# Gated delta rule in a two-model kernel: the levels of the triangular inverse get U by transposing T, the level masks move to the product, two masks of A go

## The chip, the cores and the metric

The kernel runs on one core of a Trainium2 chip. Its engines, by the short names of the profile: PE (TensorE, matmuls, with PEld for the loads of their stationary operand), DVE (VectorE), ACT (ScalarE), POOL (GpSimd) and SP (SyncE, which only issues DMAs). Each runs its own instructions in order, and they meet through semaphores. SBUF holds 128 partitions of data; PSUM, in eight banks of 128 x 512 f32, takes what PE computes. The metric is the device time of one execution in microseconds, as the median of several.

## What is computed

The reference computes two small model blocks on 512 tokens of width 1024. The change lies in the first one's gated delta rule (4 heads of 128 columns):

```python
decay = jnp.exp(jnp.where(tri, g[..., :, None] - g[..., None, :], -jnp.inf))
k_beta = k * beta[..., None]
v_beta = v * beta[..., None]
a_kk = jnp.where(strict, jnp.einsum("bnhcd,bnhed->bnhce", k_beta, k) * decay, 0.0)
lhs = a_kk + jnp.eye(CHUNK, dtype=a_kk.dtype)
rhs = jnp.concatenate([v_beta, k_beta * jnp.exp(g)[..., None]], axis=-1)
sol = lax.linalg.triangular_solve(lhs, rhs, left_side=True, lower=True, unit_diagonal=True)
u, w = sol[..., :dv], sol[..., dv:]
a_qk = jnp.where(tri, jnp.einsum("bnhcd,bnhed->bnhce", q, k) * decay, 0.0)
# then, chunk by chunk, with the state S:
v_new = u_c - w_c @ S
o_c = q_c @ S + a_c @ v_new
S = S * gl_c + k_c.T @ v_new
```

Everything else (the projections, stick-breaking attention, a short convolution, three feed-forward parts, a state space model and a latent attention) is not touched.

## The kernel before

The kernel is written engine by engine: each engine's block has a function `delta_rule()`, and the order in which the instructions stand there is the order in which the engine runs them. It takes the reference's chunks of 64 tokens as chunks of 128 (`NCH` = 4), which gives the same result, and does the four heads (`GH` = 4) of a chunk side by side: a tile of 128 x 512 f32 is one chunk with four heads, in one PSUM bank.

The delta rule has these parts. PE first sums squares for the norms of q and k (`stats`, L689), spreads the running sums g and beta over the partitions (L705, copied to `Gb` and `Bb` by DVE, L1924) and turns them to columns (L708, L709).

Then come four chunks. PE transposes k and v (L717, L719) and multiplies k with k and k with q (L725, L727) to PSUM banks 4 and 5. DVE makes `kbg`, `kdec` and `vb` (L1944 to L1946), subtracts g of the columns from g of the rows into `stage` (L1949) and bounds the difference at zero; ACT takes the exponential (L1456), which is the decay. DVE multiplies: `aqk` is bank 5 times decay (L1956), times a mask (L1957); `akk` is bank 4 times decay (L1958), times a mask (L1959), times `Bb` (L1960). The masks and the level masks lie in `gc`, loaded once. PE may not write banks 4 and 5 for the next chunk before L1960 of this one is done (`akk_done`).

After that comes the inverse T of the unit triangular matrix, for 16 matrices of 128 x 128, in seven levels (`LEVELS`): blocks of 1, 2, 4 up to 64 are joined. `Tm` holds T and `Um` its transpose, and both start as the identity (DVE, L1964). A step is one level of one chunk, 28 in all, and for each of four heads it does:

- DVE masks A for the level: `AM` = `akk` times the level mask (L1971);
- PE multiplies `AM` with `Tm` (L752); ACT copies the product from PSUM to `Xm` (L1467);
- PE multiplies `Um` with `Xm` (L739), the change of T, and `Xm` with `Um` (L741), the change of U;
- DVE subtracts them from `Tm` (L1977) and `Um` (L1978). The last level needs only U, so L739 and L1977 are left out there.

PE issues the product of step n ahead of the update of step n - 1, so that it has work while ACT copies. A 128 x 128 matmul of f32 stands in the profile as two records, so the four heads of one product are eight records; a transpose is one.

Behind the levels PE multiplies with U (L766, L768), and the state scan runs over the four chunks (L776 to L790, with DVE's L1996 to L2006): a chain from engine to engine.

The functions follow with the line numbers of the profile.

## Time and profile before

| | us |
|---|---|
| median of 3 runs | 2478.64 (2476.25 to 2479.43) |
| the profiled execution, its own time | 2479.22 |
| its span | 2477.1 |
| levels, first L752 to first L766 | 74.0 |

The span is the time from the first to the last instruction of the profiled execution. A row of the timeline gives the start in us from the span's start, the length in us of the merged piece, engine, line, operation, output and inputs, and in brackets how long the engine sat idle before it and who released it. The granted clock of PE is 1.00 at 2.4 GHz and 0.50 at 1.2 GHz; a mean between them is a share of both.

### The profile page before, as it was taken

How to read it: one execution, taken by the hardware profiler on the slowest of the kernel's cores; microseconds unless marked ns; L12 is line 12 of the kernel's file. 1: busy time of each engine (PE TensorE's matmuls, PEld its weight loads, DVE VectorE, ACT ScalarE, POOL GpSimd, SP SyncE). 2: the span in 40 equal slices, each digit the busy share in tenths (PEclk: the TensorE clock that was granted, in tenths of full speed). 3: DMA queues.
4: the chain of work that ended last, by engine and by line, in shares of the span. 5: the costliest groups of instructions: out<-in, count | busy, mean ns of one | idle time of the engine just before them, and what ended most of it. 6: DMA issues, size and time to landing. Idle time of an engine off the chain costs nothing. (4 is left out here: it accounts for less than half of the span.)

```text
span 2477.1 us, 30437 instructions
## 1 busy us (share of the span) xinstructions
PE 2329.3 (94%) x11198; PEld 1802.2 (73%) x11198; DVE 1001.8 (40%) x1403; ACT 799.2 (32%) x1226; POOL 967.8 (39%) x477
## 2 busy tenths in 40 slices
PE   6878979899998999999889999999999999999999
PEld 4648857678875788877667778887776447788887
DVE  4837524332213753775363333333045443333300
ACT  4231136322223222222324332222265443323211
POOL 3410035454442653554222355553434002555543
PEclk8978999999999999999989999999999689999999
DMA  2210011132322233353472323233221001233322
GB/s 97 94 46 19 1 55 46 61 98 93 97 84 66 93 111 111 125 159 119 137 247 76 91 89 98 93 103 94 84 85 60 1 1 60 85 96 98 103 94 92
DMA packets 69504, 214.37 MB, mean 87 GB/s; under 512 B 15536, under 2 KB 22576, under 8 KB 67376
## 3 DMA queue, kind: packets, MB, share of 16 engines
q1 hardware_dynamic: 60768, 197.30, 25.3%
q10 hardware_dynamic: 8656, 15.98, 1.8%
q8 instruction: 53, 0.87, 0.2%
q14 instruction: 27, 0.22, 0.0%
HBM read 196.21 MB, written 18.87 MB: 87 GB/s over the span
## 5 line engine op out<-in xcount | busy, mean ns | idle before, releaser
L1156 POOL TENSOR_TENSOR w_lo<-w_raw,w_hi 128x1024 fp32r<-128x1024 f32 (+2 forms) x299 | 765.4, 2561 | 1097.6 <-ACT w_hi L1310 1097.4
L603 PE MATMUL ps<-h_hi,w_hi 128*128 128x512 f32 x1536 | 618.0, 402 | 57.5 <-POOL w_lo L1156 25.2
L1310 ACT ACTIVATE w_hi<-w_raw 128x1024 fp32r<-128x1024 f32 (+2 forms) x299 | 329.6, 1103 | 936.6 <-PE ps L603 884.0
L603 PE MATMUL ps<-h_lo,w_hi 128*128 128x512 f32 x1536 | 604.5, 394 | 0.0
L603 PE MATMUL ps<-h_hi,w_lo 128*128 128x512 f32 x1536 | 604.2, 393 | 0.0
L603 PEld LDWEIGHTS ps<-h_hi,w_hi 128*128 128x128 f32 x1536 | 292.1, 190 | 145.3 <-issue 49.7
L603 PEld LDWEIGHTS ps<-h_lo,w_hi 128*128 128x128 f32 x1536 | 292.6, 190 | 62.7 <-issue 4.4
L603 PEld LDWEIGHTS ps<-h_hi,w_lo 128*128 128x128 f32 x1536 | 292.2, 190 | 62.4
L603 PE MATMUL ps<-e_hi,w_hi 128*128 128x512 f32 x352 | 140.9, 400 | 1.6 <-POOL w_lo L1156 1.6
L603 PE MATMUL ps<-e_hi,w_lo 128*128 128x512 f32 x352 | 139.7, 397 | 0.0
L603 PE MATMUL ps<-e_lo,w_hi 128*128 128x512 f32 x352 | 139.4, 396 | 0.0
L2477 DVE TENSOR_TENSOR sgate<-sgate,rs 128x512 f32<-128x512 f32 x44 | 110.1, 2502 | 43.4 <-ACT sgate L1685 43.4
L2473 DVE TENSOR_TENSOR stage<-ps,rs 128x512 f32<-128x512 f32 x44 | 30.4, 691 | 211.6 <-PE ps L603 197.1
L603 PE MATMUL ps<-f_hi,w_hi 128*128 128x512 f32 x256 | 106.1, 414 | 3.4 <-POOL w_lo L1156 3.4
L603 PE MATMUL ps<-f_hi,w_lo 128*128 128x512 f32 x256 | 102.2, 399 | 0.0
L603 PE MATMUL ps<-f_lo,w_hi 128*128 128x512 f32 x256 | 101.3, 396 | 0.0
L1161 POOL TENSOR_TENSOR y_lo<-val,y_hi 128x512 fp32r<-128x512 f32 x12 | 15.8, 1325 | 211.2 <-ACT y_hi L1314 211.2
L1827 DVE COPY stage<-ps 128x512 f32<-128x512 f32 x36 | 24.9, 691 | 147.7 <-PE ps L603 147.7
L603 PE MATMUL ps<-z_all,w_hi 128*128 128x512 f32 x256 | 82.6, 403 | 0.0
L603 PEld LDWEIGHTS ps<-e_hi,w_hi 128*128 128x128 f32 x352 | 66.1, 188 | 19.5 <-POOL w_lo L1156 2.0
L603 PEld LDWEIGHTS ps<-e_lo,w_hi 128*128 128x128 f32 x352 | 66.1, 188 | 17.5 <-issue 1.4
L603 PEld LDWEIGHTS ps<-e_hi,w_lo 128*128 128x128 f32 x352 | 66.1, 188 | 15.5
(412 smaller groups left out, 3376.9 us busy)
## 6 DMA issues: line engine op xcount, KB each, us to landing
w_raw<-in_w SPq DMA_DIRECT2D x267, 512.0 KB, 3.5
w_raw<-in_w SPq DMA_DIRECT2D x32, 704.0 KB, 4.0
w_raw<-in_w SPq DMA_DIRECT2D x12, 768.0 KB, 4.3
scratch_l<-stage ACTq DMA_DIRECT2D x16, 256.0 KB, 2.3
scratch_c<-p_buf ACTq DMA_DIRECT2D x8, 512.0 KB, 3.3
l_all<-scratch_l SPq DMA_DIRECT2D x4, 1024.0 KB, 6.0
c_pow<-scratch_c SPq DMA_DIRECT2D x4, 1024.0 KB, 7.4
toep<-scratch_t SPq DMA_DIRECT2D x4, 1024.0 KB, 9.6
```

Source lines behind the costliest of these rows:

```text
L603: mm = pe.matmul(out, w[:, slot, w0 + k, 0:m], o[:, k0 + k, :], start=first and k == 0 and n == 0, stop=last and k == k_n - 1 and n == 2)
L1156: pool.tensor_tensor(w_lo[:, slot, 0:k_n, :], w_raw[:, slot, 0:k_n, :], w_hi[:, slot, 0:k_n, :], ALU.subtract).then_inc(lo_done, 1)
L1161: pool.tensor_tensor(low, val[:, s_v % 2, :], hi, ALU.subtract).then_inc(val_lo, 1)
L1310: act.activation(w_hi[:, slot, 0:k_n, :], w_raw[:, slot, 0:k_n, :], ACT.Copy).then_inc(hi_done, 1)
L1827: dve.tensor_copy(dst, ps[:, bank, :]).then_inc(acc_free, 1)
L2473: dve.tensor_tensor(stage[:, (g0 + m) % 2, :], ps[:, (t0 + s) % 2, :], rs[:, :], ALU.mult)\
L2477: link(dve.tensor_tensor(sgate[:, m % 2, :], sgate[:, m % 2, :], rs[:, :], ALU.mult))
```

## The change

Four things change.

- **U by transposing.** PE no longer multiplies `Xm` with `Um`. Once DVE has subtracted from `Tm` (the counterpart of L1977), PE transposes the new `Tm` (`turned`), and ACT copies the result from PSUM to `Um`. This is done in all seven levels. PE's order in a step is product n, update n - 1, transposes n - 2.
- **Level masks on the product.** PE multiplies the whole `akk` with `Tm`, and DVE multiplies the result with the level mask while it takes it from PSUM to `Xm`. The mask has to be the transposed one for that, so PE transposes the seven level masks ahead of the chunks, and ACT copies them back to `gc`. `AM` is gone.
- **Half of T.** DVE subtracts only in the blocks of columns that a level can change (`halves`): 256 of 512 columns, in blocks of 1, 2, 4 up to 64.
- **Two masks of A left out.** DVE turns the inclusive mask once into `not_past`, which is 0 where the mask is 1 and -1e30 where it is 0. The subtraction of g takes the smaller of the difference and `not_past`, so that the exponential gives 0 where the mask did. The strict mask is not needed, as a level's mask never selects the diagonal.

`Tm`, `Um` and `Xm` lie in other places of SBUF (`Tm` where q was), and the identity is copied to `Tm` and `Um` by ACT, after the last product of k and q.

```diff
@@ -163,12 +163,11 @@
-        Tm, Um = at("Tm", 0, [P, NCH, GH, P]), at("Um", 8192, [P, NCH, GH, P])
-        Xm = at("Xm", 24576, [P, NCH, GH, P])
+        Tm, Um = at("Tm", 16384, [P, NCH, GH, P]), at("Um", 24576, [P, NCH, GH, P])
+        Xm = at("Xm", 32768, [P, NCH, GH, P])
-        AM = at("AM", 32768, [P, NCH, GH, P])
...
@@ -442,6 +442,10 @@
+
+        def halves(t, w, odd):
+
+            return t.rearrange("p (b q) -> p b q", q=2 * w)[:, :, odd * w:odd * w + w]
...
@@ -696,6 +700,9 @@
                         pe.wait_ge(l2_root, j - 1)
                     stats(1, bank=2 + j % 2)
                 pe.wait_ge(gc_in, 16)
+                for n in range(4):
+                    tr = pe.transpose(ps[:, 7, cs(n)], gc[:, 2 + n, :], ident[:, :])
+                tr.then_inc(lev_done, 1)
                 pe.wait_ge(g_ready, 1)
                 pe.wait_ge(ab_sig, 1)
                 for m in range(2 * GH):
...
@@ -708,6 +715,10 @@
+                pe.wait_ge(lev_copied, 1)
+                for n in range(4, LEVELS):
+                    tr = pe.transpose(ps[:, 7, cs(n - 4)], gc[:, 2 + n, :], ident[:, :])
+                tr.then_inc(lev_done, 1)
...
@@ -728,39 +739,52 @@
                     mm.then_inc(kq_done, 1)
 
 
-                def update(n):
-                    c = n % NCH
-                    pe.wait_ge(xs_done, n + 1)
-                    if n >= 2:
-                        pe.wait_ge(tu_done, n - 1)
-                    b = 4 + 2 * (n % 2)
-                    if n < NCH * (LEVELS - 1):
-                        for h in range(GH):
-                            pe.matmul(ps[:, b, cs(h)], Um[:, c, h, :], Xm[:, c, h, :], start=True, stop=True)
-                    for h in range(GH):
-                        mm = pe.matmul(ps[:, b + 1, cs(h)], Xm[:, c, h, :], Um[:, c, h, :], start=True, stop=True)
-                    mm.then_inc(dtu_done, 1)
-
-                for n in range(NCH * LEVELS):
-                    c = n % NCH
-                    pe.wait_ge(am_done, n + 1)
+                def product(n):
                     if n >= NCH:
-                        pe.wait_ge(tu_done, n - NCH + 1)
+                        pe.wait_ge(t_done, n - NCH + 1)
                     if n >= 2:
                         pe.wait_ge(xs_done, n - 1)
                     for h in range(GH):
-                        mm = pe.matmul(ps[:, 2 + n % 2, cs(h)], AM[:, c, h, :], Tm[:, c, h, :], start=True, stop=True)
+                        mm = pe.matmul(ps[:, 2 + n % 2, cs(h)], akk[:, n % NCH, h, :], Tm[:, n % NCH, h, :],
+                                       start=True, stop=True)
                     mm.then_inc(x_done, 1)
-                    if n:
+
+                def update(n):
+                    pe.wait_ge(xs_done, n + 1)
+                    if n == 0:
+                        pe.wait_ge(eye_done, 2)
+                    if n >= NCH:
+                        pe.wait_ge(u_set, n - NCH + 1)
+                    if n >= 2:
+                        pe.wait_ge(t_done, n - 1)
+                    for h in range(GH):
+                        mm = pe.matmul(ps[:, 4 + n % 2, cs(h)], Um[:, n % NCH, h, :], Xm[:, n % NCH, h, :],
+                                       start=True, stop=True)
+                    mm.then_inc(dt_done, 1)
+
+                def turned(n):
+                    pe.wait_ge(t_done, n + 1)
+                    if n >= 2:
+                        pe.wait_ge(u_set, n - 1)
+                    for h in range(GH):
+                        tr = pe.transpose(ps[:, 6 + n % 2, cs(h)], Tm[:, n % NCH, h, :], ident[:, :])
+                    tr.then_inc(tr_done, 1)
+
+                pe.wait_ge(eye_done, 1)
+                pe.wait_ge(akk_done, NCH)
+                steps = NCH * LEVELS
+                for n in range(steps + 2):
+                    if n < steps:
+                        product(n)
+                    if 0 < n <= steps:
                         update(n - 1)
-                update(NCH * LEVELS - 1)
+                    if n > 1:
+                        turned(n - 2)
                 for c in range(NCH):
-                    pe.wait_ge(tu_done, NCH * (LEVELS - 1) + c + 1)
+                    pe.wait_ge(u_set, NCH * (LEVELS - 1) + c + 1)
                     if c >= 2:
                         pe.wait_ge(u_copied, c - 1)
                         pe.wait_ge(w_copied, c - 1)
-                    if c == 1:
-                        pe.wait_ge(tu_done, NCH * LEVELS)
                     b = 2 + 2 * (c % 2)
                     for h in range(GH):
                         pe.matmul(ps[:, b, cs(h)], Um[:, c, h, :], vb[:, c, h, :], start=True, stop=True)
...
@@ -1445,12 +1469,17 @@
+                act.wait_ge(lev_done, 1)
+                act.activation(gc[:, 2:6, :].rearrange("p n c -> p (n c)"), ps[:, 7, :], ACT.Copy).then_inc(lev_copied, 1)
+                act.wait_ge(lev_done, 2)
+                act.activation(gc[:, 6:9, :].rearrange("p n c -> p (n c)"), ps[:, 7, 0:3 * P], ACT.Copy)\
+                   .then_inc(lev_copied, 1)
...
@@ -1458,14 +1487,14 @@
+                act.wait_ge(kq_done, NCH)
+                for t in (Tm, Um):
+                    act.activation(t[:, :, :, :].rearrange("p c h n -> p (c h) n"),
+                                   ident[:, :].unsqueeze(1).to_broadcast([P, NCH * GH, P]), ACT.Copy).then_inc(eye_done, 1)
-                    act.wait_ge(x_done, n + 1)
-                    if n >= NCH:
-                        act.wait_ge(dtu_done, n - NCH + 1)
-                    else:
-                        act.wait_ge(akk_done, NCH)
-                    act.activation(Xm[:, n % NCH].rearrange("p h n -> p (h n)"), ps[:, 2 + n % 2, :], ACT.Copy)\
-                       .then_inc(xs_done, 1)
+                    act.wait_ge(tr_done, n + 1)
+                    act.activation(Um[:, n % NCH].rearrange("p h n -> p (h n)"), ps[:, 6 + n % 2, :], ACT.Copy)\
+                       .then_inc(u_set, 1)
...
@@ -1917,6 +1946,8 @@
+                not_past = gc[:, 0, :]
+                link(dve.tensor_scalar(not_past, not_past, -1.0, -NEG, ALU.add, ALU.mult))
...
@@ -1946,41 +1977,32 @@
                     dve.tensor_tensor(vb[:, c], heads(ps[:, 3, :]), per_head(bcol[:, c, GH:2 * GH]), ALU.mult)\
                        .then_inc(tok_used, 1)
                     for h in range(GH):
-                        ins = dve.tensor_scalar(stage[:, c % 2, cs(h)], Gb[:, h, cs(c)], gcol[:, c, h:h + 1], 0.0,
-                                                ALU.subtract, ALU.min)
+                        ins = dve.scalar_tensor_tensor(out=stage[:, c % 2, cs(h)], in0=Gb[:, h, cs(c)],
+                                                       scalar=gcol[:, c, h:h + 1], in1=not_past,
+                                                       op0=ALU.subtract, op1=ALU.min)
                     ins.then_inc(dmin_done, 1)
                     dve.wait_ge(dec_done, c + 1)
                     dve.wait_ge(kq_done, c + 1)
                     dec = heads(stage[:, c % 2, :])
-                    mask = [gc[:, n, :].unsqueeze(1).to_broadcast([P, GH, P]) for n in range(2)]
-                    link(dve.tensor_tensor(aqk[:, c], heads(ps[:, 5, :]), dec, ALU.mult))
-                    dve.tensor_tensor(aqk[:, c], aqk[:, c], mask[0], ALU.mult)
+                    dve.tensor_tensor(aqk[:, c], heads(ps[:, 5, :]), dec, ALU.mult)
                     link(dve.tensor_tensor(akk[:, c], heads(ps[:, 4, :]), dec, ALU.mult))
-                    link(dve.tensor_tensor(akk[:, c], akk[:, c], mask[1], ALU.mult))
                     dve.tensor_tensor(akk[:, c], akk[:, c], Bb[:, :, cs(c)], ALU.mult).then_inc(akk_done, 1)
-                dve.wait_ge(akk_done, NCH)
-                eye = ident[:, :].unsqueeze(1).to_broadcast([P, NCH * GH, P])
-                for t in (Tm, Um):
-                    link(dve.tensor_copy(t[:, :, :, :].rearrange("p c h n -> p (c h) n"), eye))
-
-                def mask_level(n):
+                dve.wait_ge(lev_copied, 2)
+
+                def masked(n):
                     c = n % NCH
-                    if n >= NCH:
-                        dve.wait_ge(x_done, n - NCH + 1)
+                    dve.wait_ge(x_done, n + 1)
                     lev = gc[:, 2 + n // NCH, :].unsqueeze(1).to_broadcast([P, GH, P])
-                    dve.tensor_tensor(AM[:, c], akk[:, c], lev, ALU.mult).then_inc(am_done, 1)
+                    dve.tensor_tensor(Xm[:, c], heads(ps[:, 2 + n % 2, :]), lev, ALU.mult).then_inc(xs_done, 1)
 
                 def update(n):
-                    c, b = n % NCH, 4 + 2 * (n % 2)
-                    dve.wait_ge(dtu_done, n + 1)
-                    if n < NCH * (LEVELS - 1):
-                        dve.tensor_tensor(Tm[:, c], Tm[:, c], heads(ps[:, b, :]), ALU.subtract)
-                    dve.tensor_tensor(Um[:, c], Um[:, c], heads(ps[:, b + 1, :]), ALU.subtract).then_inc(tu_done, 1)
-
-                mask_level(0)
+                    w = 1 << n // NCH
+                    dve.wait_ge(dt_done, n + 1)
+                    part = halves(Tm[:, n % NCH].rearrange("p h n -> p (h n)"), w, 0)
+                    dve.tensor_tensor(part, part, halves(ps[:, 4 + n % 2, :], w, 0), ALU.subtract).then_inc(t_done, 1)
+
                 for n in range(NCH * LEVELS):
-                    if n + 1 < NCH * LEVELS:
-                        mask_level(n + 1)
+                    masked(n)
                     if n:
                         update(n - 1)
                 update(NCH * LEVELS - 1)
```

How the instructions stand on DVE in one of the four chunks, before: from the subtraction of g into `stage` up to the next chunk's first operation.

```order
69 L1949 TENSOR_SCALAR stage<-Gb,gcol 128x128 x4
70 L1956 TENSOR_TENSOR aqk<-ps,stage 128x512 [waits kq_done,dec_done]
71 L1957 TENSOR_TENSOR aqk<-aqk,gc 128x512 [waits dve_chain]
72 L1958 TENSOR_TENSOR akk<-ps,stage 128x512
73 L1959 TENSOR_TENSOR akk<-akk,gc 128x512 [waits dve_chain]
74 L1960 TENSOR_TENSOR akk<-akk,Bb 128x512 [waits dve_chain]
75 L1944 TENSOR_TENSOR kbg<-ps,egc 128x512 [waits tok_done]
```

The same place on DVE in the changed kernel.

```order
70 L1980 SCALAR_TENSOR_TENSOR stage<-Gb,gcol,gc 128x128 x4
71 L1987 TENSOR_TENSOR aqk<-ps,stage 128x512 [waits kq_done,dec_done]
72 L1988 TENSOR_TENSOR akk<-ps,stage 128x512
73 L1989 TENSOR_TENSOR akk<-akk,Bb 128x512 [waits dve_chain]
74 L1975 TENSOR_TENSOR kbg<-ps,egc 128x512 [waits tok_done]
```

The two products with `gc` are gone, and the subtraction reads `gc` as a third operand.

On PE, one step of the levels before (`tu_done` is the wait for DVE's subtractions, `xs_done` that for `Xm`, `am_done` that for the masked A).

```order
190 L752 MATMUL ps<-Tm,AM 128x128 [waits xs_done,am_done]
191 L752 MATMUL ps<-Tm,AM 128x128 x3
192 L739 MATMUL ps<-Xm,Um 128x128 [waits tu_done,xs_done]
193 L739 MATMUL ps<-Xm,Um 128x128 x3
194 L741 MATMUL ps<-Um,Xm 128x128 x4
```

And now (`t_done`: `Tm` is updated; `u_set`: `Um` is copied).

```order
204 L748 MATMUL ps<-Tm,akk 128x128 [waits xs_done,t_done]
205 L748 MATMUL ps<-Tm,akk 128x128 x3
206 L761 MATMUL ps<-Xm,Um 128x128 [waits t_done,u_set,xs_done]
207 L761 MATMUL ps<-Xm,Um 128x128 x3
208 L770 MATMUL ps<-ident,Tm 128x128 [waits u_set,t_done]
209 L770 MATMUL ps<-ident,Tm 128x128 x3
```

Four transposes, which read the `Tm` of one step further back, stand where four products stood.

On ACT, from the last exponential of the chunks to the levels, before.

```order
82 L1456 ACTIVATE stage<-stage 128x512 [waits dmin_done]
83 L1459 DMA scratch_t<-in_const 16x4x256
84 L1467 ACTIVATE Xm<-ps 128x512 [waits akk_done,x_done] x4
85 L1467 ACTIVATE Xm<-ps 128x512 [waits dtu_done,x_done] x24
86 L1471 ACTIVATE kbg<-ps 128x512 [waits uw_done] x4
```

And now.

```order
84 L1485 ACTIVATE stage<-stage 128x512 [waits dmin_done]
85 L1488 DMA scratch_t<-in_const 16x4x256
86 L1492 ACTIVATE Tm<-ident 128x2048 [waits kq_done]
87 L1492 ACTIVATE Um<-ident 128x2048
88 L1496 ACTIVATE Um<-ps 128x512 [waits tr_done] x28
89 L1500 ACTIVATE kbg<-ps 128x512 [waits uw_done] x4
```

The two copies of the identity stand on ACT now, and its copy in each step makes `Um` in place of `Xm`.

## Rows read from the trace of the kernel before

**Rows 1.** Engine totals of the page: busy us (share of the span) and instructions.

```profile
PE 2329.3 (94%) x11198; PEld 1802.2 (73%) x11198; DVE 1001.8 (40%) x1403; ACT 799.2 (32%) x1226; POOL 967.8 (39%) x477
```

**Rows 2.** Table by stretch: length, each engine's busy us, granted clock, DMA share, GB/s.

```profile
180.00:203.50 23.50, 14.08 (x72) 13.08 (x72) 19.41 (x43) 2.52 (x4) 0.00 (x0) 0.72 0.25 76
...
215.00:279.60 64.60, 64.45 (x578) 64.26 (x576) 45.28 (x73) 14.33 (x24) 0.00 (x0) 1.00 0.01 1
...
292.00:314.00 22.00, 14.85 (x104) 13.57 (x104) 8.07 (x17) 1.59 (x3) 0.00 (x0) 0.92 0.00 0
```

**Rows 3.** Timeline of DVE, PE and ACT in chunks 1 to 4.

```profile
182.28 0.69 DVE L1956 TENSOR_TENSOR aqk<-ps,stage 128x512 f32<-128x512 f32 x1 [0.70 <-ACT stage L1456]
183.00 0.69 DVE L1957 TENSOR_TENSOR aqk<-aqk,gc 128x512 f32<-128x512 f32 x1
183.61 0.68 DVE L1958 TENSOR_TENSOR akk<-ps,stage 128x512 f32<-128x512 f32 x1
184.33 0.69 DVE L1959 TENSOR_TENSOR akk<-akk,gc 128x512 f32<-128x512 f32 x1
185.05 0.69 DVE L1960 TENSOR_TENSOR akk<-akk,Bb 128x512 f32<-128x512 f32 x1
...
185.80 2.08 PE L725 MATMUL ps<-qkv 128*128 128x128 f32 x8 [3.85 <-DVE akk L1960]
...
189.69 0.69 DVE L1956 TENSOR_TENSOR aqk<-ps,stage 128x512 f32<-128x512 f32 x1 [1.37 <-PE ps L727]
...
194.87 0.86 DVE L1949 TENSOR_SCALAR stage<-Gb,gcol 128x128 f32<-128x128 f32 x4
195.77 0.63 ACT L1456 ACTIVATE stage<-stage 128x512 f32<-128x512 f32 x1 [6.78 <-DVE stage L1949]
...
196.57 0.69 DVE L1956 TENSOR_TENSOR aqk<-ps,stage 128x512 f32<-128x512 f32 x1 [0.83 <-PE ps L727]
...
203.49 0.69 DVE L1956 TENSOR_TENSOR aqk<-ps,stage 128x512 f32<-128x512 f32 x1 [0.88 <-PE ps L727]
```

**Rows 4.** Timeline of DVE and PE from the identity to the first product.

```profile
207.00 1.23 DVE L1964 COPY Tm<-ident 128x2048 f32<-128x2048 f32 x1
...
210.27 3.78 PE L752 MATMUL ps<-Tm,AM 128*128 128x128 f32 x16 [6.88 <-DVE AM L1971]
```

**Rows 5.** Timeline of PE in one step of the levels, and their end.

```profile
268.56 1.06 PE L741 MATMUL ps<-Um,Xm 128*128 128x128 f32 x8
...
269.46 1.06 PE L752 MATMUL ps<-Tm,AM 128*128 128x128 f32 x8
...
270.35 1.06 PE L739 MATMUL ps<-Xm,Um 128*128 128x128 f32 x8
...
271.25 1.06 PE L741 MATMUL ps<-Um,Xm 128*128 128x128 f32 x8
...
284.27 1.06 PE L766 MATMUL ps<-vb,Um 128*128 128x128 f32 x8
```

**Rows 6.** Timeline of DVE in the state scan: four three-operand operations.

```profile
300.19 1.12 DVE L2006 SCALAR_TENSOR_TENSOR S<-S,glc,ps 128x128 f32<-128x128 f32 x4 [0.20 <-PE ps L790]
```

**Rows 7.** Groups by line on ACT, shapes apart.

```profile
L1310 ACT ACTIVATE w_hi<-w_raw 128x1024 fp32r<-128x1024 f32 x259 | 273.7, 1058 | 778.0 <-PE ps L603 725.4 <-DMA w_raw<-in_w 38.5 <-PE ps L817 13.1
...
L1350 ACT ACTIVATE sq<-qkv 128x512 f32<-128x512 f32 x8 | 4.8, 615 | 0.0
```

**Rows 8.** Timeline of PE: transposes at full clock in two places.

```profile
181.35 0.60 PE L719 MATMUL ps<-ident,qkv 128*128 128x128 f32 x4
...
890.53 0.63 PE L913 MATMUL ps<-ident,p_buf 128*128 128x128 f32 x4
...
891.08 1.96 PE L923 MATMUL ps<-spar_c,p_buf 64*128 64x16 f32 x32
```

**Rows 9.** Table by stretch around transposes in two later stages.

```profile
884.00:892.00 8.00, 8.00 (x52) 6.42 (x51) 7.79 (x11) 2.70 (x4) 4.93 (x3) 1.00 0.44 135
...
1973.00:1979.00 6.00, 6.00 (x28) 3.93 (x28) 2.56 (x10) 3.84 (x13) 0.00 (x0) 0.50 0.01 3
```

More of the change, by code:

```diff
@@ L270, in build @@
         dmin_done, dec_done = sem("dmin_done"), sem("dec_done")
-        am_done, x_done, xs_done, dtu_done, tu_done = (
-            sem("am_done"), sem("x_done"), sem("xs_done"), sem("dtu_done"), sem("tu_done"))
+        x_done, xs_done, dt_done, t_done, tr_done, u_set = (
+            sem("x_done"), sem("xs_done"), sem("dt_done"), sem("t_done"), sem("tr_done"), sem("u_set"))
+        lev_done, lev_copied, eye_done = sem("lev_done"), sem("lev_copied"), sem("eye_done")
         uw_done, u_copied, w_copied = sem("uw_done"), sem("u_copied"), sem("w_copied")
```

## The prediction, made before the changed kernel had run

> **What bounds the kernel now.** I read the engine totals first: TensorE (PE) is busy in 94% of the span, far ahead of every other engine, so most of the kernel is a stream of products [rows 1]. The change touches only the delta rule, so the question is what sets the pace there, and the table by stretch of time answers it: between 180 and 203.5 us PE is busy 14.08 of 23.5 us and VectorE (DVE) 19.41, and between 215 and 279.6 us, the seven levels, PE is busy 64.45 of 64.6 us at a granted clock of 1.00 [rows 2]. So the delta rule has three regimes, and I take them one by one from the timeline: the four chunks in which aqk and akk are made (DVE and PE hand the work to each other), the set-up of Tm and Um (DVE alone, PE idle), and the levels (PE alone).
>
> In the chunks, the reader should follow one round [rows 3]. DVE starts aqk at 182.28, and its fifth operation, akk times Bb, at 185.05; at 185.80 PE, idle for 3.85 us until then, starts the next chunk's products, because they go to the two banks that DVE reads. DVE's next aqk starts 3.89 us later, at 189.69, after waiting 1.37 us for PE. A round is thus 3.52 us of DVE's five operations plus 3.89 us of PE. What DVE does in between (kbg, kdec, vb, the four subtractions of stage) lies beside PE.
>
> In the set-up PE waits 6.88 us for the first AM; two copies of the identity and one mask product come one after the other on DVE [rows 4]. In the levels one step runs from L741 at 268.56 to the next L741 at 271.25, 2.69 us, with three groups of eight matmul records about 0.89 us apart and no gap [rows 5]. The levels take from 210.27 to 284.27, the start of L766: 74.0 us [rows 4, 5].
>
> **Masks of A left out.** The two mask products go (L1957, L1959); one subtraction gets a third operand. On the path of DVE in a round stood 0.72 + 0.61 + 0.72 + 0.72 + 0.75 us (start to start; an operation that waits for the one before takes 0.72, one that does not 0.61). What is left is 0.61 (aqk) + 0.72 (akk) + 0.75 (akk times Bb until PE starts) = 2.08 against 3.52, so 1.44 us a chunk [rows 3]. Against it stands the subtraction, which becomes a three-operand one: four of the old kind take 0.86 us, four three-operand ones of the same size, one operand of them in PSUM, 1.12 us [rows 3, 6]. The new one reads only SBUF, so its cost lies between 0 and 0.26 us; I take 0.26. In chunk 1 it is on the path, as aqk at 182.28 waits for ScalarE's (ACT) exponential. In chunk 2 PE is late by 1.37 us and covers it. In chunk 3 the exponential starts at 195.77 with 0.63 us to run, and aqk starts at 196.57, so only about 0.1 us of cover is left, and some 0.15 us comes through; the same in chunk 4. Sum: 1.18 + 1.44 + 1.29 + 1.29 = 5.2 us. PE's clock moves it: it stands at 0.72 on average in this stretch, and the rounds of chunks 3 and 4 have shorter PE parts (3.36 us from 193.21 to 196.57) than chunk 2 (3.89) because part of them ran at 2.4 GHz. If both become as slow as chunk 2 the sum falls to 4.1. If all PE parts became shorter, the exponential would be last and little more would come, so I take 6 at most.
>
> **Set-up.** After akk's last product DVE did 3.27 us of work (207.00 to 210.27) before PE could start [rows 4]. Now the identity is copied by ACT, which is idle then, as soon as the last kq products are done, and no mask comes ahead of the first product. Does ACT make it? An ACT operation on 512 elements takes 0.615 us, on 1024 elements 1.058, so 0.44 per 512 and, worked out, about 1.95 us for 2048 [rows 7]. It starts when DVE's aqk does, 203.49, and akk's last product now lands 2.1 us after that, so Tm is there at the same moment. Um's copy ends some 2 us later; the first two products of four heads, at half clock, took 3.78 us and cover it [rows 4]. Gain 3.3 us. If ACT took twice the time (the identity is read again and again), Tm would be 1.8 us late: 1.5 to 3.3.
>
> **The levels.** Before, a step has three groups of eight records; the last four steps have two. Now a step has two groups of eight (akk with Tm, Um with Xm) and four transposes, in all 28 steps. The groups stay at 0.893 (2.68 / 3). A transpose of 128x128 is one record. How far apart do they stand? Four of L719 last 0.60 us with the last one's own 0.27 in it, so (0.60 - 0.27) / 3 = 0.11 each; four of L913 push the next instruction out by 0.55 us, so 0.14 each [rows 8]. I take 0.125, and four make 0.50 us (0.44 to 0.55). Step: 0.893 x 2 + 0.50 = 2.29 us, and 28 of them 64.0 us (62.3 to 65.4). The old sum is 24 x 2.68 + 4 x 1.79 = 71.5 us against 74.0 measured; the 2.5 us over it are the start at half clock and small waits, which I keep, and I add 0.3 us for the last transpose, which must wait for DVE's last subtraction. New levels 66.8 us, gain 7.2 us (5.8 to 8.9).
>
> What else a step holds lies beside PE. DVE has one 512-element mask product and one 256-element subtraction with a strided pattern. The first is of the 0.61 to 0.72 kind; the second lies between half of that and, if the pattern costs, the whole [rows 3]: 1.0 to 1.4 us of 2.29. ACT copies one PSUM tile, 0.6 us. A product is masked and back in some 1.0 us, while PE spends 0.893 + 0.50 + 0.893 us between a product's end and the update that needs it. If this cover went, each step would pay the difference.
>
> **Small parts.** Seven transposes of the level masks are new on PE, four ahead of the sums of g and three ahead of the transposes of chunk 1, with two ACT copies. ACT is idle there; chunk 1's aqk is released by ACT and not by PE [rows 3], so I cost them at nothing. Without that cover they would be 7 x 0.125 us at full and twice that at half clock, 0.9 to 1.75 us. The masks' first inversion on DVE is one 128x128 operation in an idle stretch. The DMAs that ACT issues in the chunks stay in their order; SP's and POOL's queues are not changed, and POOL has no work in these stretches [rows 2].
>
> **Sum.** 5.2 + 3.3 + 7.2 = 15.7 us. All that follows waits on semaphores of work behind the delta rule, with nothing fixed in time, so I let the whole go through. The profiled execution took 2479.22 us (span 2477.1), so 2463.5 us by its own time; it stands 0.6 us above the median of three, 2478.64, and by the median I get **2463 us**. The ends of the terms give 11.4 to 18.2 us. The clock in the state scan behind the levels is 0.92 over 22 us [rows 2]: 16% of that at half clock, about 1.8 us lost, which can vanish or double when everything moves.
>
> **Rivals.**
> *1. The clock falls in the levels (slower).* If transposes did not keep PE at full clock, a step would take twice 2.29. In the attention stage there is a stretch of 6.00 us, about half transposes, in which PE shows as busy throughout and stays at 0.50 [rows 9]. Plain matmuls did not need that long: the levels begin with sixteen records in 3.78 us, twice the time that they take later, and from 215 us on the clock is 1.00 [rows 2, 4]. That speaks for it. Against it: the transposes of L913 stand among products in a stretch at 1.00 [rows 8, 9], and here four fifths of a step are matmuls, and the levels open with five groups of them, some 6 us, before the first transpose. Price: 28 x 4.57 = 128 us against 66.8, so +61.2 - 15.7 = 45.5 slower, 2524 us; each step at half clock costs 2.29, so from seven such steps on the kernel is slower than before.
> The Trainium skill, page "TensorE: Matmul & The Clock Gate", section "Part 4: PE-mode transpose", says that transpose mode does not count as busy for the clock in the way matmuls do. By that rule the attention row is no accident; whether a fifth of transposes is enough, no row here shows.
>
> *2. Transposes do not overlap.* One lasts 0.27 us, as above. If four stood end to end, a step would be 1.79 + 1.09 = 2.88, the levels 80.6 + 2.8 = 83.4 us, 9.4 more than now: about 2479.5, no change. The two spacings above speak against it. The same page and section gives about 275 ns for one transpose in a kernel; by the rows that is the duration, not the spacing.
>
> *3. A round trip through DVE or ACT sets the step.* The step stays at about 2.69 and only the other two parts come, 8.5 us: 2470 us. It needs the strided subtraction to take over twice the 0.69 us of a whole tile.
>
> *4. The clock rises earlier,* in chunks 2 to 4 or in the scan: up to 3 us more, about 2460 and down to 2456.
>
> **Chances.** Forecast, with its terms' ends (2459 to 2468): 0.78. Rival 1: 0.05. Rival 2: 0.05. Rival 3: 0.08. Rival 4 beyond the forecast's own end: 0.04. The range 2456 to 2470 holds the first, the fourth and most of the third. A measurement of this kernel can tell about 0.2%, 5 us, from no change: faster than 2473.7 has 0.90, within 0.05 (rival 2), slower 0.05 (rival 1).
>
> **What would show it.** In the changed kernel's timeline: the start of a chunk's first kq matmul to the next, about 5.9 us in place of 7.4 and 6.9; the first product of the levels about 2.1 us behind the last aqk; a step of 2.2 to 2.35 us with PE unbroken and the clock at 1.00; transposes 0.11 to 0.14 us apart; the levels 67 us from first product to L766's counterpart. I am wrong if PE shows gaps in the steps (a wait for Xm, Tm or Um), if the clock shows 0.50 beyond the first 5 us of the levels, or if the stages behind take back what the delta rule gives.

## The result, and the profile after

| | runs | median, us | range of the runs, us |
|---|---|---|---|
| before, on the same chip | 4 | 2479.03 | 2476.25 to 2480.62 |
| changed kernel | 4 | 2453.83 | 2447.36 to 2458.81 |
| before, all runs of the study | 82 | 2480.3 | 2466.1 to 2485.9 |
| changed kernel, with a later set of 6 | 10 | 2456.1 | 2447.4 to 2461.1 |

The ratio is 0.9898 [0.9871, 0.9925], 25 us less; the later set alone gives 0.9905 [0.9886, 0.9923]. Forecast were 2463 us and a range of 2456 to 2470. The change gives more than its forecast and, by these four runs, 2 us more than the range allowed; the median of all ten runs, 2456.1 us, lies on the range's lower bound.

The engine totals of the changed kernel's page, the counterpart of [rows 1]:

```profile
span 2457.0 us, 30260 instructions
...
PE 2314.6 (94%) x11125; PEld 1784.8 (73%) x11125; DVE 977.4 (40%) x1370; ACT 803.9 (33%) x1230; POOL 968.6 (39%) x477
```

PE's busy time fell by 14.7 us. Share and rank of the engines tell nothing of the change; the stages do. The next table is worked out from the starts of the first instruction of each line named, in two traces of either kernel (a later run of each, below, gives the second; the line numbers are those of the kernel before).

| stretch, us | before | changed |
|---|---|---|
| sums of g, first L705 to first L725 | 15.8, 15.9 | 15.5, 14.4 |
| chunks, first L725 to last `aqk` | 27.6, 27.9 | 23.0, 23.2 |
| last `aqk` to the first product of the levels | 6.8, 6.8 | 2.2, 2.2 |
| levels, to L766 | 74.0, 73.8 | 64.2, 65.3 |
| products with U, to L785 | 12.9, 12.9 | 12.9, 12.9 |
| scan and norms, to L817 | 43.6, 45.5 | 42.2, 43.6 |
| delta rule, L705 to L817 | 180.7, 182.8 | 160.1, 161.7 |
| latent attention, first L1098 to last L1124 | 144.7, 132.8 | 144.0, 144.0 |
| span | 2477.1, 2466.6 | 2457.0, 2452.1 |

Four of the seven transposes of the level masks stand ahead of the first L705 and so outside this count; it starts at 160.0 and 159.8 us before and at 163.5 and 160.6 in the changed kernel.

The timeline of the changed kernel in the chunks and the set-up, the counterpart of [rows 3, 4] (start, length, engine, line; in brackets the idle time before and who ended it):

```profile
190.92 0.69 DVE L1987 TENSOR_TENSOR aqk<-ps,stage 128x512 f32<-128x512 f32 x1 [0.88 <-PE ps L738]
...
192.98 1.16 PE L736 MATMUL ps<-qkv 128*128 128x128 f32 x8 [1.30 <-DVE akk L1989]
...
194.64 1.13 DVE L1980 SCALAR_TENSOR_TENSOR stage<-Gb,gcol,gc 128x128 f32<-128x128 f32 x4
...
195.81 0.63 ACT L1485 ACTIVATE stage<-stage 128x512 f32<-128x512 f32 x1 [5.11 <-DVE stage L1980]
...
196.47 0.69 DVE L1987 TENSOR_TENSOR aqk<-ps,stage 128x512 f32<-128x512 f32 x1 [0.69 <-ACT stage L1485]
...
198.54 1.16 PE L736 MATMUL ps<-qkv 128*128 128x128 f32 x8 [2.63 <-DVE akk L1989]
...
201.97 1.91 ACT L1492 ACTIVATE Tm<-ident 128x2048 f32<-128x2048 f32 x1
202.02 0.69 DVE L1987 TENSOR_TENSOR aqk<-ps,stage 128x512 f32<-128x512 f32 x1 [0.69 <-ACT stage L1485]
203.35 0.69 DVE L1989 TENSOR_TENSOR akk<-akk,Bb 128x512 f32<-128x512 f32 x1
203.79 1.89 ACT L1492 ACTIVATE Um<-ident 128x2048 f32<-128x2048 f32 x1
...
204.19 3.60 PE L748 MATMUL ps<-Tm,akk 128*128 128x128 f32 x16 [3.59 <-DVE akk L1989]
```

Two things are to be seen. PE's eight records take 1.16 us in chunks 3 and 4, where the same chunks took 1.54 and 1.59 us before and chunk 2 took 2.08 [rows 3]: the clock is up in both now. And `aqk` is released by ACT (0.66 us after the exponential began), so a round has become a loop of DVE and ACT alone: 5.55 us from `aqk` at 196.47 to `aqk` at 202.02, in which PE is idle for 2.63 us. At the end ACT's first copy of the identity is done at 203.88, before `akk` at 204.04, and the first product stands 2.17 us behind the last `aqk`, as forecast (2.1).

PE, DVE and ACT in one step of the levels and at their end, the counterpart of [rows 5]:

```profile
215.19 1.06 PE L748 MATMUL ps<-Tm,akk 128*128 128x128 f32 x8
215.39 0.60 ACT L1496 ACTIVATE Um<-ps 128x512 f32<-128x512 f32 x1 [1.63 <-PE ps L770]
...
216.08 1.06 PE L761 MATMUL ps<-Xm,Um 128*128 128x128 f32 x8
216.28 0.69 DVE L1996 TENSOR_TENSOR Xm<-ps,gc 128x512 f32<-128x512 f32 x1 [0.91 <-PE ps L748]
...
216.98 0.60 PE L770 MATMUL ps<-ident,Tm 128*128 128x128 f32 x4
217.18 0.42 DVE L2002 TENSOR_TENSOR Tm<-Tm,ps 128x256 f32<-128x256 f32 x1 [0.20 <-PE ps L761]
...
217.41 1.06 PE L748 MATMUL ps<-Tm,akk 128*128 128x128 f32 x8
...
267.22 1.33 PE L770 MATMUL ps<-ident,Tm 128*128 128x128 f32 x8
268.39 1.06 PE L790 MATMUL ps<-vb,Um 128*128 128x128 f32 x8
```

A step goes from 215.19 to 217.41, 2.22 us, with no gap on PE: 0.89 + 0.90 + 0.43. DVE and ACT sit idle in every step. The clock over the levels, from the table by stretch (length, each engine's busy us, granted clock):

```profile
208.00:268.00 60.00, 59.92 (x540) 59.69 (x539) 30.31 (x55) 15.67 (x27) 0.00 (x0) 1.00 0.01 2
```

### The profile page after: what moved, and what is told of

Read it like the earlier page. It is cut to its first block and busy times, and to the rows that moved or that the text cites. A ratio compares the mean times of both kernels' runs of the same rounds, so it can differ in the third digit from the quotient of the medians.

```text
span 2457.0 us, 30260 instructions
## 1 busy us (share of the span) xinstructions
PE 2314.6 (94%) x11125; PEld 1784.8 (73%) x11125; DVE 977.4 (40%) x1370; ACT 803.9 (33%) x1230; POOL 968.6 (39%) x477
## 5 line engine op out<-in xcount | busy, mean ns | idle before, releaser
L1185 POOL TENSOR_TENSOR y_lo<-val,y_hi 128x512 fp32r<-128x512 f32 x12 | 15.8, 1326 | 190.9 <-ACT y_hi L1338 190.9
L607 PEld LDWEIGHTS ps<-e_lo,w_hi 128*128 128x128 f32 x352 | 66.1, 188 | 18.2 <-issue 1.4
```

The costliest lines, as they stand in the source:

```text
L607: mm = pe.matmul(out, w[:, slot, w0 + k, 0:m], o[:, k0 + k, :], start=first and k == 0 and n == 0, stop=last and k == k_n - 1 and n == 2)
```

## The experiments

**Both kernels again.** No edit; the question is how far one trace and three runs can be trusted.

> The changed kernel once more, for a second trace and more times. Theory A (the path): the whole gain is the delta rule's. In its profile the rule became 20.4 us shorter (chunks 5.8, set-up 3.4, levels 9.8, state scan 1.4), so the median should lie at 2479 - 20 = 2459 us, and a second trace should show the same steps (chunk round 5.6 us, step 2.22 us, levels 64.2 us). Theory B (the clock): PE stands at half clock for a shorter time outside the delta rule for good, because all stages have moved against it; then the median stays at 2450 to 2455 and the trace shows fewer half-clock stretches in stages that the change does not touch than the trace of before does (about 164 us of them there).

> The kernel before, unchanged, for a second trace. Theory A: 2479 us within 2 us, delta rule as before, half-clock time outside it may differ by chance. Theory B: half-clock time outside the delta rule is again near 164 us, with stretches in the same places.

Measured: 2456.17 us (6 runs) for the changed kernel, between the 2459 of theory A and the 2450 to 2455 of theory B, and 2480.69 (12 runs) for the one before, ratio 1.0001 [0.9988, 1.0015]. The time at half clock outside the delta rule, theory B's mark, is 160 and 130 us in the two traces of before and 147 and 133 in those of the changed kernel: two traces of one kernel differ by more than the kernels do, so it decides nothing. The runs of the kernel before reach from 2468.7 to 2485.3, where the three shown ahead of the prediction lay within 3.2 us. The two traces of before differ by 10.5 us of span, and 11.8 of that is in the latent attention, which nothing here touches. The table by stretch over the same 125 us there, the first trace and then the second:

```profile
1915.00:2040.00 125.00, 121.39 (x524) 58.00 (x522) 52.83 (x153) 54.31 (x171) 0.00 (x0) 0.74 0.00 1
```

```profile
1915.00:2040.00 125.00, 119.98 (x566) 59.83 (x564) 56.05 (x165) 61.22 (x193) 0.00 (x0) 0.81 0.01 4
```

The same program got a mean clock of 0.74 in this stretch in one execution and 0.81 in the other. A comparison of two spans can be wrong by 12 us from this stage alone, so what follows goes by stages within the trace and by medians of many runs.

**The masks of A alone.** The kernel before, with `not_past` and without the two mask products:

```diff
-                        ins = dve.tensor_scalar(stage[:, c % 2, cs(h)], Gb[:, h, cs(c)], gcol[:, c, h:h + 1], 0.0,
-                                                ALU.subtract, ALU.min)
+                        ins = dve.scalar_tensor_tensor(out=stage[:, c % 2, cs(h)], in0=Gb[:, h, cs(c)],
+                                                       scalar=gcol[:, c, h:h + 1], in1=not_past,
+                                                       op0=ALU.subtract, op1=ALU.min)
...
-                    dve.tensor_tensor(aqk[:, c], aqk[:, c], mask[0], ALU.mult)
...
-                    link(dve.tensor_tensor(akk[:, c], akk[:, c], mask[1], ALU.mult))
```

> Only the two masks of A are left out, everything else as before. Predicted for this part: 5.2 us; the trace of the changed kernel suggests 5.8 with a faster clock in chunks 3 and 4. Theory A: 2473.5 us and chunk rounds of 5.6 to 6.0 us in place of 7.4, 6.9, 6.9. Theory B: the total may differ from that by 5 us or more either way, with the difference in untouched stages.

Measured: 2470.48 us, ratio 0.9956 [0.9941, 0.997], which is 10.9 us less [7.4, 14.6]. From the timeline:

```profile
188.40 0.69 DVE L1958 TENSOR_TENSOR aqk<-ps,stage 128x512 f32<-128x512 f32 x1 [0.70 <-ACT stage L1456]
...
193.95 0.69 DVE L1958 TENSOR_TENSOR aqk<-ps,stage 128x512 f32<-128x512 f32 x1 [0.69 <-ACT stage L1456]
...
199.71 0.69 DVE L1958 TENSOR_TENSOR aqk<-ps,stage 128x512 f32<-128x512 f32 x1 [0.91 <-PE ps L727]
...
205.03 3.78 PE L752 MATMUL ps<-Tm,AM 128*128 128x128 f32 x16 [5.42 <-DVE AM L1971]
```

The rounds are 5.55 and 5.76 us, and `aqk` is released by ACT where PE is early, as in the changed kernel. The rounds and the set-up together are 5.7 us shorter than before and the delta rule as a whole 6.1, so the term of 5.2 holds within its 4.1 to 6. That the median fell by 5 us more than the trace shows is taken up below.

**The transposes as full matmuls.** One line of the changed kernel:

```diff
-                        tr = pe.transpose(ps[:, 6 + n % 2, cs(h)], Tm[:, n % NCH, h, :], ident[:, :])
+                        tr = pe.matmul(ps[:, 6 + n % 2, cs(h)], Tm[:, n % NCH, h, :], ident[:, :], start=True, stop=True)
```

> The changed kernel with each transpose done as an ordinary f32 matmul with the identity: eight records of PE a step in place of four, everything else the same. If transposes are worth their record count: the step goes from 2.22 to 2.67 us, 28 steps cost 12.5 us, 2466 to 2471 us. Rival (rule that transposes keep the clock from full): the clock outside and in the levels would rise and give part of it back; in the levels it is 1.00 already, so nothing is expected from it there.

Measured: 2469.98 us, ratio 0.995 [0.9931, 0.9968]; levels 76.7 us. One step in its timeline:

```profile
235.73 1.06 PE L748 MATMUL ps<-Tm,akk 128*128 128x128 f32 x8
...
236.62 1.06 PE L761 MATMUL ps<-Xm,Um 128*128 128x128 f32 x8
...
237.51 1.06 PE L770 MATMUL ps<-ident,Tm 128*128 128x128 f32 x8
...
238.41 1.06 PE L748 MATMUL ps<-Tm,akk 128*128 128x128 f32 x8
```

Eight records of L770 stand where four stood, the step is 2.68 us, and the levels are 11.3 to 12.5 us longer than with transposes. So the gain of the levels is that a transpose is one record and a matmul two. At the full price of a matmul the levels are 2.8 us longer than the 73.9 of before, as the last four steps, which had two groups, now have three as well: leaving out the third product by itself brings nothing.

**The changed kernel made as long as the one before.** 23 groups of four products whose results nobody reads, ahead of the levels:

```diff
+                for n in range(PAD):
+                    for h in range(GH):
+                        pe.matmul(ps[:, 7, cs(h)], akk[:, n % NCH, h, :], akk[:, n % NCH, h, :], start=True, stop=True)
```

> The changed kernel with 23 groups of four products (eight records each) that nothing reads put on PE between the chunks and the levels: 23 x 0.893 = 20.5 us. By the traces the delta rule (first sum of g to first attention product) is then as long as before, about 181 us against 180.8 and 182.8. Measured so far against the traces: masks alone 10.9 us faster where its delta rule is only 6 shorter, the full turn 12.4 where it is 7.9 shorter, the change 23.6 where it is 21. Theory B (the stages behind the rule meet the clock at another point): with the length restored the kernel is at 2480 us within 2. Theory C (something of the change helps outside the delta rule whatever its length): it stays 3 to 5 us faster, 2476.

Measured: 2476.95 us against 2478.97, ratio 0.9994 [0.9978, 1.0009], with a delta rule of 180.8 us in the trace (before: 180.7 and 182.8). With its length given back the kernel is within 0.2% of the one before. That does not decide between the theories: 2476.95 lies nearer to theory C's 2476 than to theory B's 2480, but the kernel before ran at 2478.97 beside it, and the interval of the ratio, 5.5 us less to 2.2 us more, holds no gain as well as one of 3 to 5 us. The levels begin at full clock behind the padding:

```profile
223.60:286.00 62.40, 62.32 (x559) 61.94 (x559) 31.15 (x56) 15.64 (x27) 0.00 (x0) 1.00 0.00 1
```

They take 62.8 us, 1.4 to 2.6 less than without the padding: so much does the start at half clock cost.

**The identity copied by ACT alone.** The kernel before with L1964 moved to ACT, and the tiles laid out so that this is possible (`Tm`, `Um` and `Xm` where the changed kernel has them, `AM` elsewhere); nothing else:

```diff
+                act.wait_ge(kq_done, NCH)
+                for t in (Tm, Um):
+                    act.activation(t[:, :, :, :].rearrange("p c h n -> p (c h) n"),
+                                   ident[:, :].unsqueeze(1).to_broadcast([P, NCH * GH, P]), ACT.Copy).then_inc(eye_done, 1)
...
-                for t in (Tm, Um):
-                    link(dve.tensor_copy(t[:, :, :, :].rearrange("p c h n -> p (c h) n"), eye))
```

> The kernel before with one edit: the identity is copied by ACT after the last product of k and q. From the last aqk to the first level product 6.78 us before; without DVE's two copies 2.5 us less, 4.3 us (the first mask product of A stays). Levels and chunks as before: 74 us and rounds of 7.4, 6.9, 6.9 us.

One run, 2474.04 us. From its timeline:

```profile
203.99 1.91 ACT L1467 ACTIVATE Tm<-ident 128x2048 f32<-128x2048 f32 x1 [0.63 <-PE ps L728]
204.06 0.69 DVE L1964 TENSOR_TENSOR aqk<-ps,stage 128x512 f32<-128x512 f32 x1 [1.36 <-PE ps L728]
...
207.56 1.90 DVE L1976 TENSOR_TENSOR AM<-akk,gc 128x512 f32<-128x512 f32 x3
208.40 3.75 PE L756 MATMUL ps<-Tm,AM 128*128 128x128 f32 x16 [4.45 <-DVE AM L1976]
```

The first product stands 4.34 us behind the last `aqk` and not 6.78 [rows 3, 4]: 2.4 us for two copies that took DVE 2.5. The last 0.8 us of the set-up term is the mask product, still here in front of PE. The levels (74.1 us) and the chunks (28.0 us) are as before, as expected. ACT took 1.91 and 1.89 us; worked out were 1.95.

**The level masks on A again.** The changed kernel, but DVE masks `akk` one step ahead, and ACT copies both `Xm` and `Um` (the transposes of the masks are gone too):

```diff
-                        mm = pe.matmul(ps[:, 2 + n % 2, cs(h)], akk[:, n % NCH, h, :], Tm[:, n % NCH, h, :],
+                        mm = pe.matmul(ps[:, 2 + n % 2, cs(h)], AM[:, n % NCH, h, :], Tm[:, n % NCH, h, :],
...
-                    dve.tensor_tensor(Xm[:, c], heads(ps[:, 2 + n % 2, :]), lev, ALU.mult).then_inc(xs_done, 1)
+                    dve.tensor_tensor(AM[:, c], akk[:, c], lev, ALU.mult).then_inc(am_done, 1)
```

> The changed kernel with the level masks back on A (DVE masks A one step ahead, ACT copies the product to Xm and the transposes to Um, no transposed masks). If PE alone sets the step, it stays at 2.22 us although DVE and ACT do 0.6 us more each, and only the first mask product, 0.7 us, comes back on the path: the level part of the change is all U by transposing. If a round trip through ACT sets it (rival 3 of the prediction), the step grows, as ACT then does 1.2 us of 2.22 in each.

One run, 2445.70 us. One step:

```profile
236.72 1.06 PE L744 MATMUL ps<-Tm,AM 128*128 128x128 f32 x8
...
237.61 1.06 PE L757 MATMUL ps<-Xm,Um 128*128 128x128 f32 x8
237.81 0.60 ACT L1490 ACTIVATE Xm<-ps 128x512 f32<-128x512 f32 x1 [0.30 <-PE ps L744]
...
238.50 0.60 PE L766 MATMUL ps<-ident,Tm 128*128 128x128 f32 x4
...
238.94 1.06 PE L744 MATMUL ps<-Tm,AM 128*128 128x128 f32 x8
```

The step is 2.22 us again, with ACT carrying 1.2 us of it: neither engine sets it, and where the mask is applied makes no difference that shows to the levels (65.5 us). It costs the set-up 0.7 us (2.9 from the last `aqk` to the first product in place of 2.2: the mask product in front of it). The low time says nothing by itself: the latent attention took 131.6 us in this trace, 12.4 less than in the two of the changed kernel.

**Both kernels with PE kept busy.** Matmuls of the identity that nobody reads were put into the sums of squares, the sums of g, PE's waits for `akk`, and ahead of the levels (2, 2, 8 and 28 of them in the kernel before; 2, 2, 4 and 12 in the changed one), so that the clock should be the same in both:

```diff
+            def idle_work(n):
+                for _ in range(n):
+                    pe.matmul(ps[:, 6, 0:P], ident[:, :], ident[:, :], start=True, stop=True)
...
                     if c:
+                        idle_work(8)
                         pe.wait_ge(akk_done, c)
```

> The kernel before, with small matmuls of the identity that nothing reads where PE waits: two after each sum of squares and before each wait of the g sums, eight before each wait for akk, 28 before the levels. If they keep the granted clock at 1.00 from 150 us on, the sums of g go from 15.9 to some 10 us, the kq products of a chunk from 3.4 to 1.9 us (DVE then sets the rounds, 6.9 to 7.2 us), the levels start at full clock (72 us in place of 74): delta rule 171 to 174 us in place of 181, total 2471 to 2474. If they do not (the matmuls with 8 partitions still count as idle), nothing changes but small delays.

> The same with the changed kernel (four before each wait for akk, twelve before the levels). This takes the clock out of the comparison: theory A, corrected, says that the surplus over the predicted 15.7 us is (a) transposes that cost 0.44 and not 0.50 us a step, 1.7, (b) smaller starting losses of the levels, (c) a clock that by chance stood higher in the sums of g and the scan, 2.6 us. With the clock at 1.00 in both, (b) and (c) go, and the difference to the kernel before with PE kept busy should be 5.2 + 3.3 + 8.9 = 17.4 us in the delta rule, 17 +- 4 in the total. Theory B says that it stays at 21 to 24. Delta rule 153 to 156 us.

Measured: 2482.89 us (ratio 1.002 [1.0001, 1.0038]; expected were 2471 to 2474) and 2465.48 (0.9949 [0.9931, 0.9966]). Between the two lie 17.4 us, where 17 +- 4 were expected, but each median is known to some 4.5 us only. In the traces the chunks and the set-up are 33.4 and 25.0 us, the levels 72.1 and 62.8: 8.4 and 9.3 us apart, 17.7 together. The whole delta rules, 187.3 and 167.3 us (expected were 171 to 174 and 153 to 156), lie 20.0 apart, as the state scan still took 47.2 us at a clock of 0.78 in the one and 44.0 at 0.88 in the other. So the clock is the same in both in the chunks and the levels, but not behind them, and the 17.4 us in time agree with the forecast's terms in part by luck. The sums of g went wrong in both. From the table by stretch of the kernel before as it was, then with PE kept busy:

```profile
164.00:173.00 9.00, 9.00 (x11) 3.00 (x11) 3.46 (x5) 0.00 (x0) 0.00 (x0) 0.50 0.00 0
```

```profile
166.00:180.00 14.00, 14.00 (x27) 6.43 (x27) 2.78 (x5) 0.00 (x0) 0.00 (x0) 0.50 0.00 0
...
184.00:209.00 25.00, 17.20 (x138) 16.44 (x138) 22.47 (x47) 2.76 (x5) 0.00 (x0) 0.96 0.23 71
217.00:289.00 72.00, 71.81 (x642) 71.62 (x641) 48.67 (x78) 16.72 (x28) 0.00 (x0) 1.00 0.01 1
```

The changed kernel with PE kept busy, chunks and levels:

```profile
186.00:207.00 21.00, 13.99 (x119) 13.23 (x119) 18.27 (x39) 2.33 (x4) 0.00 (x0) 1.00 0.28 85
210.00:272.00 62.00, 61.92 (x555) 61.54 (x554) 31.15 (x56) 16.71 (x28) 0.00 (x0) 1.00 0.01 1
```

In the chunks the extra matmuls did what they should (0.96 against 0.72 in [rows 2]). In the sums of g, whose matmuls use 8 partitions (8x128 with 8x512), PE shows as busy without a gap and stays at 0.50, with and without them; there they only stood in the way, two of them some 1.15 us a round, and the stretch grew from 15.9 to 21.7 us and, in the changed kernel, from between 14.4 and 15.5 to 22.5. These 7 to 8 us are most of the 9.4 us by which the changed kernel with PE kept busy is slower than it is without (2465.5 against 2456.1).

**Level 0 without products.** At level 0 T is still the identity, so the step is U = I - (`akk` masked). DVE makes that in its wait for the exponential, PE only transposes it to T, and ACT copies four tiles; the other 24 steps are unchanged:

```diff
+                def pair_of(c):
+                    lev = gc[:, 2, :].unsqueeze(1).to_broadcast([P, GH, P])
+                    return dve.tensor_tensor(pairs[c], akk[:, c], lev, ALU.mult)
...
+                    dve.tensor_tensor(Um[:, c], eye, pairs[c], ALU.subtract).then_inc(eye_done, 1)
...
-                for n in range(steps + 2):
+                turned(0)
+                turned(1)
+                turned(2)
+                product(NCH)
+                turned(3)
+                for n in range(NCH + 1, steps + 2):
```

> A version meant to beat both: in level 0 T is the identity, so U is the identity minus masked A. DVE makes it (the mask products of chunks 0 to 2 while it waits for the exponential), PE only transposes it to T, and the eight products of level 0's steps and the copies of the identity go. From the last product of akk: first level product about 1.8 us later, then 24 steps of 2.22 us, 4 transposes and the start at half clock: about 59 us to the first U product against 64.2. Expected 5 us less than the changed kernel, 2450 us. If DVE's extra products in the chunks are not hidden by the wait for the exponential, chunk rounds grow from 5.6 to 6.2 us and 1.8 us of it is lost.

> The same with the version without products in level 0: 5 us less than the changed kernel with PE kept busy, and the three ahead transposes at full clock: delta rule 147 to 150 us, total 2443 to 2447, the fastest so far.

Measured: 2453.07 us (5 runs, ratio 0.9902 [0.9884, 0.9921]), and 2458.69 (0.992 [0.9894, 0.9945]) with the idle matmuls. From the timeline of the first:

```profile
201.56 1.29 DVE L2007 TENSOR_TENSOR Um<-ident,val 128x512 f32<-128x512 f32 x2
...
202.31 3.04 PE L772 MATMUL ps<-ident,Um 128*128 128x128 f32 x12 [3.61 <-DVE Um L2007]
...
205.14 1.92 PE L750 MATMUL ps<-Tm,akk 128*128 128x128 f32 x8
```

The levels are 55.3 us, 9 to 10 less; but the first product stands 5.6 us behind the last `aqk` and not 2.2. It waits for DVE's `Um`, PE's transposes and ACT's first copies, one after the other. With the clock up, in the version with idle matmuls, it is 4.8 us, so only 0.9 of the 3.5 us more is the half clock. DVE's extra products are nearly hidden: the rounds are 5.95, 5.55 and 5.55 us, where the changed kernel has 5.74, 5.55 and 5.55. The delta rule is 156.4 us long, 4.4 less than the changed kernel's mean; 5 were expected. In time it is 3 us below the ten runs of the changed kernel, which their standard deviation of 4 us does not settle. With PE kept busy it is 6.8 us below the changed kernel measured beside it (2458.69 against 2465.48, 6 and 12 runs with standard deviations of 3 and 4 us), which is clear, and its delta rule is 159.3 us against 167.3; the 2443 to 2447 us and the 147 to 150 of the expectation were missed with the sums of g (20.6 us) and the levels' later start. It is thus faster than the kernel before in both forms, and than the changed one in the form in which the runs can tell.

## Why the prediction was right or wrong

The forecast was 15.7 us; by the medians of all runs it is 24.2. Of the 8.5 us between, 1.9 are in the levels, 0.8 in the masks and the set-up, 2.5 in stretches for which the sum had nothing (the sums of g and the scan), and 3.3 lie outside the delta rule; these last are not explained.

**What bounds it: right.** Three regimes were named, and each moved by its own mechanism.

**Masks left out: right, a size off.** The term was 5.2 us, with 6 as the most, and "if all PE parts became shorter, the exponential would be last". That is what happened: three of four `aqk` are released by ACT, where before only the first was. From the first L725 to the last `aqk` 4.6 us went where the terms make 3.8 (three times 1.44, less 0.26, 0.15 and 0.15 for the subtractions), and 1.3 more behind it, where they make 1.4: 6.0 in all, the stated most. A round takes 5.55 us, and 5.74 once, where 5.9 was to be seen. The four three-operand subtractions took 1.13 us against 1.12 assumed.

**Set-up: right.** Last `aqk` to first product went from 6.8 to 2.2 us, by 4.6, which is the forecast 3.3 plus the 1.3 of chunk 4. ACT's copy had the length and the place forecast; experiment "the identity copied by ACT alone" shows 2.4 us of it by itself.

**The levels: the mechanism right, the term too small.** Forecast 7.2 us, measured 9.1 (73.9 to 64.8 as means), just beyond the term's own end of 8.9. The step that failed is the price of four transposes, 0.50 us, the middle of 0.44 and 0.55. They cost 0.43, a step 2.22 and not 2.29, and 28 steps 62.3 us and not 64.0. The spacing of L719 in [rows 8], taken inside one group, was the right row; the 0.14 of L913 is worked out over the change to another kind of matmul, and its own four records, 0.63 us in all, make (0.63 - 0.27) / 3 = 0.12. The rest is the start and the waits, 1.9 to 3.1 us where 2.8 were kept.

**What lies beside PE: right.** `Xm` is written at 216.97, 0.7 us after the last record of its product (216.25) and well ahead of its use in the next step, and PE waits for nothing in the steady steps; with ACT at 1.2 us a step nothing changed either.

**The clock: named, but with too little weight.** In the two pairs of traces the sums of g are 0.9 us shorter and the scan 1.6. The scan's 1.6 us are chance: its instructions are the same, and of the study's thirteen traces nine have it at 43.5 to 44.0 us, with 42.2 and 42.3 in two that descend from the changed kernel and 45.5 and 47.2 in two that descend from the one before. The sums of g are 15.8 to 16.1 us in the four traces without idle matmuls that descend from the kernel before, and 14.4 to 15.6 in the six that descend from the changed one, some 0.5 us apart; why is not shown. With 9.2 of masks and set-up, and 9.1 of the levels, the delta rule is 20.9 us shorter in these pairs (some 19 without what is chance), where 15.7 were forecast and 18.2 were the sum of all upper ends. Rival 4 had such a gain at 0.04. With PE kept busy, and the clock at 0.96 to 1.00 in the chunks and 1.00 in the levels of both, 17.7 us remain in these stages; the forecast's terms with the measured price of the transposes make 17.4 (5.2 + 3.3 + 8.9, the last being 71.5 - 62.3 less 0.3 for the last transpose). So of the whole, between 17 and 18 us are instructions.

**The rivals.** 1, the clock falls: refuted, 1.00 from 208 to 268 us. 2, no overlap: refuted; four transposes that each last 0.27 us take 0.43 together. 3, a round trip sets the step: refuted; the strided subtraction takes 0.42 us, and would have had to take twice 0.69.

**The range.** It failed at its lower end, 2456, for two reasons. The levels' term had 8.9 as its most, and the stretches beside the terms had nothing. And it took the three runs shown, 2476 to 2479, for the kernel's own spread, where 82 runs spread over 20 us; the ten runs of the changed kernel spread over 14 us. Whether the median comes out at 2454 or at 2456 is chance at that spread; that the sum was short by more than a third is not.

**What stays open.** By the medians of all runs 24.2 us went, by stages 20.9; the masks alone gave 10.9 in time and 6.1 in the trace. In both cases some 3 to 5 us lie outside the delta rule. The rest of the span (without the delta rule and the latent attention) is 2151.7 and 2150.9 us before, 2153.0 and 2146.5 changed, so one trace shows nothing there and the other 5 us. Those 5 us lie ahead of the end of the state space model, which nothing here touches: from the end of the delta rule to the first product behind that model it is 984.2 and 985.3 us before, 983.6 and 978.5 changed, and 980 to 985 in the other nine traces, of both kinds. Whether a shorter delta rule shifts what comes after it into a better clock, or medians of 10 and 82 runs with a standard deviation of 4 to 5 us are simply that uncertain, these runs do not tell apart; the padded kernel, 2.0 us below the one before by the medians with an interval that reaches from 5.5 less to 2.2 more, leaves both.

## What to carry to other kernels

When T and its transpose are both kept up to date by products, a PE transpose of the new T costs half of the second product in f32 (0.43 us for four against 0.89), because it is one record and not two; ask first whether DVE and ACT have room for the one copy more. Price such a swap by the spacing of records inside one group, not by their durations. And before a range is set, look at how the clock differs between the stages that the change touches, and take the spread from more than three runs.

## What the runs showed of the hardware that was not expected

- **Transposes of 128x128 f32.** Their records last 272 to 273 ns each and stand 0.11 us apart at full clock. The Trainium skill, page "TensorE: Matmul & The Clock Gate", section "Part 4: PE-mode transpose", has about 275 ns for one (of bf16) in a kernel and says that the mode does not engage the fast clock. The duration agrees (L770, f32: 273 ns median), and with a fifth of the time in transposes the clock was 1.00 for 60 us. Pure transposes were not tried at length.
- **A strided subtraction on DVE** of 256 elements takes 0.42 us whatever its blocks are (1 to 64 columns). The view of one line, its durations as min/median/max over all seven levels:

```profile
L2002 DVE TENSOR_TENSOR Tm<-Tm,ps x28: 420/422/423, 208.7 to 267.4; 128x256 f32<-128x256 f32 x28
```

- **A copy of the identity over 2048 elements** takes ACT 1.91 us and DVE 1.23 [rows 4].
- **Matmuls over 8 partitions** (8x128 with 8x512) kept PE busy in the profile at 0.50 for 9 us and, with identity matmuls between them, for 14 us.
- **The clock is not the program's alone:** an untouched stage, the latent attention, took 144 us in some executions and 132 in others.
